# Opening of a two-layer trunk: first weights between x's quarters, and two stream tiles on x without its root

**Profile.** How to read it: one execution, slowest core, us unless ns; L and a number is a source line. 1 busy time by engine, 2 the same in 40 slices (tenths; PEclk the granted TensorE clock), 3 DMA queues, 4 the chain that set the end, 5 groups by cost and what they waited for, 6 DMA issues and landing times.

```text
span 2574.2 us, 46083 instructions
## 1 busy us (share of the span) xinstructions
PE 2568.0 (100%) x15223; PEld 2253.1 (88%) x15223; DVE 1791.6 (70%) x2592; ACT 1415.9 (55%) x2182; POOL 220.7 (9%) x197
## 2 busy tenths in 40 slices
PE   9999999999999999999999999999999999999999
PEld 8888888888888888888888888888888888888888
DVE  8787877875677777775555686777777777775444
ACT  6767667754455555554444465665555555554333
POOL 0211222122100000000111000102200000000000
PEclk9999999999999999999999999999999999999999
DMA  6655665655565555556666575334555556556665
GB/s 213 236 197 190 200 197 196 203 178 184 179 196 188 190 187 187 193 188 187 189 188 194 193 232 201 117 98 140 187 189 188 188 186 194 188 187 186 189 190 169
DMA packets 139483, 481.59 MB, mean 187 GB/s; under 512 B 17329, under 2 KB 19441, under 8 KB 138384
## 3 DMA queue, kind: packets, MB, share of 16 engines
q1 hardware_dynamic: 136448, 467.20, 57.1%
q0 software_dynamic: 2368, 12.68, 1.4%
q10 hardware_dynamic: 592, 0.71, 0.1%
HBM read 478.28 MB, written 2.16 MB: 187 GB/s over the span
## 4 chain that ended last, share of the span: by engine, by line
PE 91%; DVE 4%; ACT 2%; issue 2%; ACTq 0%; DVEq 0%; POOL 0%; POOLq 0%
PE ps L838 48%; PE ps L837 25%; PE pq L838 5%; PE po L838 3%; PE pq L837 3%; PE po L837 1%; DVE w_lo L1257 1%; PE po L1140 1%; DVE cv L1365 1%; ACT w_hi L441 1%; ACT wcum L536 0%; PE pq L1126 0%; PE ps L897 0%; PE pq L855 0%; PE pq L856 0%
## 5 line engine op out<-in xcount | busy, mean ns | idle before, releaser
L1257 DVE TENSOR_TENSOR w_lo<-raw,w_hi 128x1024 fp32r<-128x1024 f32 (+1 forms) x896 | 1094.5, 1224 | 613.6 <-ACT w_hi L441 612.5
L441 ACT ACTIVATE w_hi<-raw 128x1024 fp32r<-128x1024 f32 (+1 forms) x896 | 933.2, 1043 | 803.1 <-PE ps L838 698.5
L838 PE MATMUL ps<-xn,w_hi 128*128 128x512 f32 x3904 | 1358.8, 392 | 0.0
L837 PE MATMUL ps<-xn,w_lo 128*128 128x256 f32 x3904 | 1098.2, 281 | 0.4 <-DVE gpad L1266 0.2
L838 PEld LDWEIGHTS ps<-xn,w_hi 128*128 128x128 f32 x3904 | 730.4, 187 | 159.3
L837 PEld LDWEIGHTS ps<-xn,w_lo 128*128 128x128 f32 x3904 | 737.7, 189 | 4.6 <-DVE w_lo L1257 1.8
L838 PE MATMUL ps<-hid,w_hi 128*128 128x512 f32 x1408 | 488.2, 391 | 0.0
L837 PE MATMUL ps<-hid,w_lo 128*128 128x256 f32 x1408 | 394.2, 280 | 0.0
L838 PEld LDWEIGHTS ps<-hid,w_hi 128*128 128x128 f32 x1408 | 263.3, 187 | 57.7
L837 PEld LDWEIGHTS ps<-hid,w_lo 128*128 128x128 f32 x1408 | 266.1, 189 | 0.0
L838 PE MATMUL pq<-xn,w_hi 128*128 128x512 f32 x528 | 184.4, 391 | 0.0
(11 more groups left out here) (297 smaller groups left out, 2446.6 us busy)
## 6 DMA issues: line engine op xcount, KB each, us to landing
raw<-w_gu SPq DMA_DIRECT2D x352, 512.0 KB, 3.8
raw<-w_ssm_in SPq DMA_DIRECT2D x158, 512.0 KB, 3.8
raw<-w_down SPq DMA_DIRECT2D x128, 448.0 KB, 3.8
raw<-w_nsa_in SPq DMA_DIRECT2D x82, 512.0 KB, 4.2
raw<-w_ssm_out SPq DMA_DIRECT2D x64, 512.0 KB, 3.6
raw<-w_down SPq DMA_DIRECT2D x64, 512.0 KB, 4.0
raw<-w_nsa_out SPq DMA_DIRECT2D x32, 512.0 KB, 3.7
wcum<-cum_scratch POOLq DMA_DIRECT2D x8, 1024.0 KB, 7.9
```

The costliest lines, as they stand in the source:

```text
L441: act.activation(w_hi[:, slot, 0:n * P], raw[:, slot, 0:n * P], ACT.Copy).then_inc(unit_rounded, 1)
L837: pe.matmul(acc[:, n:2 * n], w_lo[:, slot, cols], x[:, kb, 0:n], start=(kb == 0), stop=False, skip_group_check=True)
L838: mm = pe.matmul(acc[:, 0:2 * n], w_hi[:, slot, cols], x[:, kb, 0:2 * n], start=False, stop=(kb == n_blocks - 1), skip_group_check=True)
L1257: TT(w_lo[:, slot, 0:n * P], raw[:, slot, 0:n * P], w_hi[:, slot, 0:n * P].bitcast(F32), ALU.subtract).then_inc(unit_split, 1)
```

**Timings so far.**

| what | value |
|---|---|
| time, median of 3 | 2575.72 us |
| profiled execution: its time, and its span | 2575.84 us, 2574.2 us |
| busy over the span: TensorE, VectorE, ScalarE, GpSimd | 2568.0, 1791.6, 1415.9, 220.7 us |
| VectorE busy in 10 to 15 us, in 45 to 50 us, in 75 to 80 us | 1.96, 4.79, 1.86 us of 5 |
| weight loads of TensorE busy in 30 to 35 us, in 45 to 50 us, in 85 to 90 us | 4.43, 4.12, 4.40 us of 5 |
| squares of x's first three quarters begin on ScalarE | 5.21, 6.50, 7.81 us |
| ScalarE: rounding of one quarter, of one unit, one table load | 1.06, 1.04, 1.28 us |
| VectorE: low part of one unit, of one quarter | 1.22, 1.23 us |

**Reference program.**

```python
def rms_norm(x, w):
    y = xf * lax.rsqrt(jnp.mean(xf * xf, axis=-1, keepdims=True) + EPS)
    return (y * w.astype(jnp.float32)).astype(x.dtype)

h = rms_norm(x, mix_norm[0])
z, xbc, dt = _split(h @ w_in, ...)           # mamba2_mixer
xbc = jax.nn.silu(causal_dwconv(xbc, conv_w, conv_b))
dt = jax.nn.softplus(dt + dt_bias)
```

**Change tried.** The two loads of the plain weights move: one follows x's first quarter, the other its third. TensorE multiplies the plain blocks of a quarter between the sums of squares, in place of products of constants. The quarters of x, weighted but not scaled (`xg`), are rounded and split into `xu` by ScalarE and VectorE. The two stream tiles behind the plain one run on `xu`; each of their sums is multiplied by the root in a second instruction. GpSimd scales x (`xy`), and ScalarE and VectorE round and split it into `xn` in the first four steps of the body; the third stream tile waits for it quarter by quarter. The dt work begins one step later.

```diff
+RAW_TILES = 2
...
+                xu = sb("xu", [P, D_TILES, 2 * T], F32R, st2)
+                xg = [sb(f"xg{c}", [P, 4, T], F32, st2) for c in range(4)]
                 xsq = sb("xsq", [P, D_TILES, T], F32, st2)
-                xg = [sb(f"xg{c}", [P, 4, T], F32, st2) for c in range(4)]
-                xy = [sb(f"xy{c}", [P, 4, T], F32, st2) for c in range(4)]
+                xy = [xsq[:, 4 * c:4 * c + 4] for c in range(4)]
...
             for c, (m0, m1) in enumerate(X_PIECES):
                 sp.dma_start(resid[:, m0:m1], x_in[:, m0:m1]).then_inc(x_landed[c], 16)
-            for c in range(2):
-                sp.dma_start(w0[:, c], w_ssm_in[1, :, c * UNIT * P:(c + 1) * UNIT * P]).then_inc(w0_landed[c], 16)
+                if c in (0, 2):
+                    sp.dma_start(w0[:, c // 2], w_ssm_in[1, :, c // 2 * UNIT * P:(c // 2 + 1) * UNIT * P]).then_inc(w0_landed[c // 2], 16)
             sp.dma_start(wdt[:], w_ssm_in[0].rearrange("p (k c) -> p k c", c=P)[:, :, 0:HEADS]).then_inc(wdt_landed, 16)
...
             for c, (m0, m1) in enumerate(X_PIECES):
                 act.wait_ge(x_landed[c], 16)
                 act.activation(xsq[:, m0:m1], resid[:, m0:m1], ACT.Square).then_inc(xsq_ready, 1)
-            stream_std(0)
+                if m1 % 4 == 0:
+                    k = m1 // 4 - 1
+                    act.wait_ge(xg_ready, k + 1)
+                    act.activation(xu[:, 4 * k:4 * k + 4, 0:T], xg[k][:], ACT.Copy).then_inc(xu_rounded, 1)
+            round_unit(0, unit_sizes[0])
+            round_unit(1, unit_sizes[1])
             act.dma_start(cst[:, D_TILES:N_CONST], consts_in[:, D_TILES:N_CONST]).then_inc(consts_landed, 16)
             act.dma_start(hc[:], head_in).then_inc(consts_landed, 16)
+            stream_std(0)
...
             def first_high(k):
 
                 act.wait_ge(xy_ready, k + 1)
-                act.activation(xn[:, 4 * k:4 * k + 4, 0:T], xy[k][:], ACT.Copy).then_inc(xn_rounded, 1)
-
-            first_high(0)
-            round_unit(0, unit_sizes[0])
-            first_high(1)
-            round_unit(1, unit_sizes[1])
-            first_high(2)
-            first_high(3)
-            act.wait_ge(consts_landed, 32)
+                act.activation(xn[:, 4 * k:4 * k + 4, 0:T], xy[k], ACT.Copy).then_inc(xn_rounded, 1)
...
             def dt_part(v):
 
                 if v == 0:
+                    act.wait_ge(consts_landed, 32)
                     act.wait_ge(dt_done, 1)
...
-                elif v == 2:
+                elif v == 3:
...
-                elif v == 11:
+                elif v == 12:
...
-                elif v == 15:
+                elif v == 16:
...
                     round_unit(p.unit0 + RING + v, nxt[v], g, p.body)
+                    if not scan and v < 4:
+                        first_high(v)
...
             constants(WARM)
+
+            def plain_block(kb):
+
+                pe.wait_ge(w0_landed[kb // UNIT], 16)
+                pe.wait_ge(xg_ready, kb // 4 + 1)
+                return pe.matmul(bank(ph["ssm"], 0, 0)[:, 0:T], w0[:, kb // UNIT, kb % UNIT * P:(kb % UNIT + 1) * P], xg[kb // 4][:, kb % 4],
+                                 start=(kb == 0), stop=(kb == D_TILES - 1))
+
+            def dt_block(kb):
+
+                return pe.matmul(ps[4][kb % 2 * HEADS:(kb % 2 + 1) * HEADS, 0:T], wdt[:, kb], xg[kb // 4][:, kb % 4],
+                                 start=(kb < 2), stop=(kb >= D_TILES - 2))
+
             for c, (m0, m1) in enumerate(X_PIECES):
                 pe.wait_ge(xsq_ready, c + 1)
                 for m in range(m0, m1):
                     mm = pe.matmul(ps[2][m % 4 * ROWS:(m % 4 + 1) * ROWS, 0:T], ones[:, 0:ROWS], xsq[:, m], start=(m < 4), stop=(m >= D_TILES - 4))
-                if c < 3:
-                    constants(3)
-            mm.then_inc(xss_summed, 1)
-
-            def plain_block(kb):
-
-                pe.wait_ge(w0_landed[kb // UNIT], 16)
-                pe.wait_ge(xg_ready, kb // 4 + 1)
-                return pe.matmul(bank(ph["ssm"], 0, 0)[:, 0:T], w0[:, kb // UNIT, kb % UNIT * P:(kb % UNIT + 1) * P], xg[kb // 4][:, kb % 4],
-                                 start=(kb == 0), stop=(kb == D_TILES - 1))
-
-            plain_block(0)
-            pe.wait_ge(xss_copied, 1)
-            pe.matmul(ps[2][:, T:2 * T], ones[:], xss[:], start=True, stop=True).then_inc(ssum_done, 1)
-            for kb in range(1, D_TILES):
-                mm = plain_block(kb)
+                if m1 == D_TILES:
+                    mm.then_inc(xss_summed, 1)
+                if m1 % 4 == 0:
+                    for kb in range(m1 - 4, m1):
+                        mm = plain_block(kb)
             mm.then_inc(tile0_done, 1)
             pe.wait_ge(wdt_landed, 16)
             for kb in range(D_TILES):
-                mm = pe.matmul(ps[4][kb % 2 * HEADS:(kb % 2 + 1) * HEADS, 0:T], wdt[:, kb], xg[kb // 4][:, kb % 4],
-                               start=(kb < 2), stop=(kb >= D_TILES - 2))
+                if kb == D_TILES // 4:
+                    pe.wait_ge(xss_copied, 1)
+                    pe.matmul(ps[2][:, T:2 * T], ones[:], xss[:], start=True, stop=True).then_inc(ssum_done, 1)
+                mm = dt_block(kb)
             mm.then_inc(dt_done, 1)
             constants(1)
             p = ph["ssm"]
             for c in range(2):
                 pe.wait_ge(unit_split, c + 1)
-                blocks(bank(p, 0, 1), xn, range(8 * c, 8 * c + 8), c, p.blocks, quarters=True)
+                blocks(bank(p, 0, 1), xu, range(8 * c, 8 * c + 8), c, p.blocks, quarters=xu_ready)
...
             def ssm_body(g, scan=True):
                 for v in range(0 if scan else 4, p.body):
-                    gemm_unit(p, g, v, xn)
+                    raw_tile = not scan and v // 2 <= RAW_TILES
+                    if not scan and v // 2 == RAW_TILES + 1:
+                        pe.wait_ge(unit_split, p.unit0 + v + 1)
+                        blocks(bank(p, 0, v // 2), xn, range(v % 2 * UNIT, v % 2 * UNIT + UNIT), (p.unit0 + v) % RING, p.blocks, quarters=xn_ready)
+                    else:
+                        gemm_unit(p, g, v, xu if raw_tile else xn)
                     if scan:
                         for at, stage in SCAN_PE:
                             if at == v:
                                 stage(g - 1)
-                    elif v == 15:
+                    elif v == 16:
                         turn_dt()
 
...
-            def scaled(k):
-                TT(xy[k][:], xg[k][:], rstd[:].unsqueeze(1).broadcast_to([P, 4, T]), ALU.mult).then_inc(xy_ready, 1)
+            def weighted_quarter(k):
+
+                for c, (m0, m1) in enumerate(X_PIECES):
+                    if m0 // 4 != k:
+                        continue
+                    dve.wait_ge(x_landed[c], 16)
+                    for m in range(m0, m1):
+                        last = TS(xg[k][:, m % 4], resid[:, m], col("mix_norm", m), None, ALU.mult)
+                last.then_inc(xg_ready, 1)
+
+            def raw_rest(k):
+
+                dve.wait_ge(xg_ready, k + 1)
+                dve.wait_ge(xu_rounded, k + 1)
+                TT(xu[:, 4 * k:4 * k + 4, T:2 * T], xg[k][:], xu[:, 4 * k:4 * k + 4, 0:T].bitcast(F32), ALU.subtract).then_inc(xu_ready, 1)
 
             def rest(k):
+                dve.wait_ge(xy_ready, k + 1)
                 dve.wait_ge(xn_rounded, k + 1)
-                TT(xn[:, 4 * k:4 * k + 4, T:2 * T], xy[k][:], xn[:, 4 * k:4 * k + 4, 0:T].bitcast(F32), ALU.subtract).then_inc(xn_ready, 1)
+                TT(xn[:, 4 * k:4 * k + 4, T:2 * T], xy[k], xn[:, 4 * k:4 * k + 4, 0:T].bitcast(F32), ALU.subtract).then_inc(xn_ready, 1)
 
             dve.wait_ge(gains_landed, 16)
-            for c, (m0, m1) in enumerate(X_PIECES):
-                dve.wait_ge(x_landed[c], 16)
-                for m in range(m0, m1):
-                    last = TS(xg[m // 4][:, m % 4], resid[:, m], col("mix_norm", m), None, ALU.mult)
-                if m1 % 4 == 0:
-                    last.then_inc(xg_ready, 1)
+            weighted_quarter(0)
+            weighted_quarter(1)
+            weighted_quarter(2)
+            raw_rest(0)
+            weighted_quarter(3)
+            raw_rest(1)
+            raw_rest(2)
             dve.wait_ge(xss_summed, 1)
             dve.tensor_copy(xss[:], ps[2][:, 0:T]).then_inc(xss_copied, 1)
+            raw_rest(3)
+            split_unit(0, unit_sizes[0])
+            split_unit(1, unit_sizes[1])
             stream_rstd(0)
-            dve.wait_ge(xg_ready, 4)
-            scaled(0)
-            scaled(1)
-            rest(0)
-            split_unit(0, unit_sizes[0])
-            rest(1)
-            scaled(2)
-            scaled(3)
-            rest(2)
-            split_unit(1, unit_sizes[1])
-            rest(3)
-            dve.wait_ge(consts_landed, 32)
 
             def dt_in():
 
+                dve.wait_ge(consts_landed, 32)
...
+                if is_body(g, 0) and k <= RAW_TILES:
```

(49 more changed lines are left out.)

**Forecast.** VectorE was taken to set the pace up to about 60 us; its column changes by -2.0 + 1.4 + 1.5 + 2 + 0.5 = about +3.4 us, giving 2579.1 us, range 2574.0 to 2583.0 us.

**After the run.** About level: a run takes 0.33% more time than it did.

The changed kernel takes 2584.01 us (median of 8 runs, 2580.71 to 2585.00) where the kernel before takes 2575.66 us in the same comparison (8 runs, 2572.68 to 2576.14): ratio 1.0033, 95% interval 1.0023 to 1.0042. It is slower by about 8 us, outside the forecast range of 2574.0 to 2583.0 us. The profiled execution took 2583.80 us with a span of 2582.1 us; before it was 2575.84 and 2574.2 us. VectorE's first step on the state scan, at 114.0 us before, stands at 122.3 us after: the whole loss arises ahead of it.

What follows compares the result with a forecast made beforehand.

Steps and rivals of the forecast that it cites:

- an estimate for the four products is 0.5 to 2 us on VectorE's path: Opening: GpSimd and VectorE slow each other during GpSimd's four products; 0.5 to 2 us, entered in the sum as 0.5.
- Some 1.5 us: After the root: VectorE idle until GpSimd's first scaled product (about 2 us at best) and ScalarE's 1.06 us rounding are done.
- about 2 us: At the fourth unit: VectorE idle about 2 us more, as ScalarE rounds it only after its dt work with a table load.
- VectorE's wait for x's second quarter: Opening: two 512 KB weight loads now stand between x's quarters, so VectorE waits some 1.4 us for the second.
- The idle 3.05 us around the root: VectorE's two idle stretches of 1.75 and 1.30 us around the root can be filled: -3.05 us.
- near 19: TensorE's first stream product, at 23.18 us before, could start near 19 us; alone, a gain of about 4 us.
- nearly every split from 40 to 60 us: Kernel before, 40 to 60 us: TensorE waits briefly for nearly every split of a weight unit, so VectorE sets the pace.
- VectorE's added work: Opening: four multiplications leave VectorE, four subtractions come, two tiles need a second 0.42 us multiplication: +1.0 us.
- The strongest way to the other side: Waits overlap VectorE's remaining work, only removed idle time counts, TensorE's 4 us early start keeps about 2 us: 2573.7 us.
- the fourteenth split: The split starting at 59.28 us before, last late one VectorE alone causes; the time moves as VectorE's work moves there.

**Why the prediction was wrong.**

It forecast slower by 3.4 us, and the kernel became slower by 8.35 us (2584.01 against 2575.66), a loss of over 0.2% to which it gave a chance of 0.18. The direction was right, and so was the engine that sets the pace, VectorE; one term was sized wrongly.

**Main cause.** GpSimd's four products of 128x1024 cost VectorE about 7 us, and VectorE sets the pace of the opening: TensorE waits 7.6 us there for VectorE's splits (the subtractions that form a weight unit's low part). Without the products (the unscaled x split in their place) the fifth weight unit's split starts at 28.26 us, with them at 35.30, and the ratio to the kernel before goes from 1.0033 to 1.0006. The kernel before with the same four products added, which nobody reads, became as slow as the change: ratio 1.0036. In these traces, while GpSimd multiplies two operands from SBUF, a VectorE instruction of 128x1024 with two operands from SBUF waits for the product to end, and the next product waits for that instruction. Of the 7.04 us, 4.4 are three held instructions (2.25, 2.36 and 3.43 us instead of about 1.23), and about 2.4 are longer idle time (3.13 + 0.96 us against 1.70); the rest is a later start.

**The step that failed: "an estimate for the four products is 0.5 to 2 us on VectorE's path".** This term was for the two engines slowing each other, and the forecast took 0.5 us for it. Measured, it is 4.4 us as blocking alone, and 8.5 us when nobody waits for the products, so that VectorE meets all four. The forecast read one row of the kernel before as two engines that slow each other in proportion: two splits in 4.57 us where 2.44 is usual. Taken by itself, the first of the two splits reads:

```profile
81.43 2.54 DVE L1257 TENSOR_TENSOR w_lo<-raw,w_hi 128x1024 fp32r<-128x1024 f32 x1 [2.34 <-ACT w_hi L441]
```

It ends at 83.97 us, and GpSimd's product beside it, 81.00 with 1.89 us, at 82.89. The end stands 1.08 us behind the other's end, nearly a whole split of 1.22 us: the split had not been slow, it had not begun. The second split (83.89 with 2.11 us) ends 1.08 us behind GpSimd's next instruction (82.85 with 2.07 us) in the same way. Read so, each meeting costs VectorE the rest of a product, up to 1.9 us by that row; with the three meetings that took place the forecast's sum, 2.9 us without this term, would by this estimate have been up to 8.6 us.

The Trainium skill, "SBUF — State Buffer", section "Who interferes with whom", states that a VectorE instruction with two SBUF inputs contends with a GpSimd instruction that reads SBUF, as an exclusive lock held for the whole instruction, and that one with at most one SBUF input, outside its two-port modes, does not. The traces agree on both: 3.45 us for a split beside a product, and 0.41 us, unchanged, for a product with one input in PSUM.

**The forecast idle time: right in sum, partly by luck.** "Some 1.5 us" behind the root and "about 2 us" at the fourth unit were 3.13 and 0.96 us: together 4.09 against 3.5 us, since the forecast had one too short and the other too long. The first is longer mainly because GpSimd's first product took 3.37 us and not the 2 us put for it: VectorE's split held it up in turn, and a product that was not held up took 2.40 us. With the products kept and nobody waiting for them the kernel took 2583.42 us, a ratio of 1.0029 against 1.0033. So taking the waits away does not make it faster: where they go, blocking takes their place.

**The opening.** The forecast said that VectorE's wait for x's second quarter would be 1.4 us; it is 1.66, and a wait of 0.84 us for the rounding of a weight unit that landed late came on top. The idle 3.05 us around the root were filled as forecast. The stream could start only at 21.59 us and not near 19: TensorE works without a gap from 9.48 us on, with 1.99 us for the four plain blocks of each quarter and 3.9 us for the dt columns. The forecast also had TensorE wait for nearly every split from 40 to 60 us of the kernel before; there its weight loads waited for four of the seven, by 0.3 to 0.5 us each.

**The sum with the measured terms.** VectorE's added work +1.0 (as forecast), filled idle time -3.05, the opening's waits +1.66 and +0.84, idle time behind the root +3.13 and +0.96, less 0.73 us that stood before the fourth unit, blocking +4.4: +8.2 us. The spans differ by 7.9 us.

**"The strongest way to the other side", that TensorE's early start would keep about 2 us.** It did not happen, and would not have without GpSimd either: with no products the fourteenth split, the one whose start the forecast took as its measure, starts at 59.36 us, and before it was 59.28. With VectorE scaling x instead of GpSimd the kernel took 2577.92 us, ratio 1.0016 (1.0007 to 1.0025): less of a loss, since VectorE's own 4.7 us cost less than GpSimd's help, but still a loss.

**What to carry to other kernels.**

Moving an elementwise product with two SBUF operands from a busy VectorE to GpSimd can cost VectorE more than doing it: here 4.7 us of work were taken off and about 7 us of blocking and waiting came back. Where two engines overlap, compare the end of the long instruction with the end of the other engine's: one usual duration apart means turns, not sharing, and the price is then up to a whole instruction of the other engine for each meeting (1.0 to 2.2 us here). An earlier start of TensorE was worth nothing here, where another engine's column of work set when its operands were ready.

**What the runs showed of the hardware that was not expected.**

VectorE and GpSimd take strict turns here. With nobody waiting for the products VectorE had its next instruction ready each time, and still four products met four instructions, each held for 1.9 to 2.2 us; the engine that was waiting came next, also where the other issued its next instruction at once. The duration in a row includes this waiting: one and the same product reads as 2.40 us or as 3.40.

In the profiled execution with VectorE scaling x (2580.29 us) the granted TensorE clock was 0.88 in 35 to 40 us and 0.77 in 40 to 45, so in parts of these stretches it was at the lower of its two levels, 1.2 GHz; TensorE was busy for 3.03 of the first 5 us, with one wait of 2.0 us that ended at 37.49 us. The change had four such stretches in a row (3.09 to 3.38 us busy) at 1.00. VectorE was busy 4.86 us of 5 through both stretches; what the lower clock cost was not tried.
